# Five taps instead of two of each depthwise channel on TensorE, and three channel sums moved from VectorE to GpSimd

### Which function is being tuned?

```python
def conformer_conv(x, w_in, b_in, conv_w, conv_b, ln_g, ln_b, w_out, b_out):
    a, g = jnp.split(x @ w_in + b_in, 2, axis=-1)
    h = a * jax.nn.sigmoid(g)
    h = lax.conv_general_dilated(
        h, conv_w[:, None, :].astype(h.dtype), window_strides=(1,),
        padding=[(CONV_KERNEL - 1, 0)],
        dimension_numbers=("NWC", "WIO", "NWC"),
        feature_group_count=D_MODEL) + conv_b
    h = jax.nn.silu(layer_norm(h, ln_g, ln_b))
    return h @ w_out + b_out

def squared_relu_mlp(x, w1, w2):
    return jnp.square(jax.nn.relu(x @ w1)) @ w2

def second_block(x, ...):
    for i in range(DEPTH):
        ...
        h = rms_norm_2(x, mix_norm[i])
        y = conformer_conv(h, ...)
        x = x + y
        x = x + squared_relu_mlp(rms_norm_2(x, mlp_norm[i]), mlp_w1[i], mlp_w2[i])
    return x
```

### What does the change do?

NPE goes from 2 to 5: three more taps of each second-half channel become matmuls with diagonal matrices, and VectorE is left 26 of the 31. Three sums over the second half's channel tiles (of squares for the first norm, of Yh, of the squared deviations) go from VectorE to GpSimd. The taps of channels 2, 3 and 4 on TensorE, and with them ScalarE's copies and diagonals, stand earlier, those sums' matmuls after whole blocks, VectorE's taps are dealt out anew, and two panels are split earlier.

```diff
--- before.py
+++ after.py
@@ -94,7 +94,7 @@
 
 
 CUT = 700
-NPE = 2
+NPE = 5
 TILES = (0, 7, 1, 6, 2, 5, 3, 4)
 ATT = 0.49
 
@@ -2667,20 +2667,11 @@
             e.wait_ge(*src_by(kc))
             e.tensor_tensor(sgt[h], src(0) if kc == 1 else sgt[h], src(kc), OP.add).then_inc(*g_e.up(key, h, kc))
 
-    def part_dve(e, key, h, kc, src_by, src, free):
-        if kc == 1:
-            e.wait_ge(*free)
-            e.wait_ge(*src_by(0))
-        else:
-            e.wait_ge(*v_e.by("part", key, h, kc - 1))
-        e.wait_ge(*src_by(kc))
-        e.tensor_tensor(sgt[h], src(0) if kc == 1 else sgt[h], src(kc), OP.add).then_inc(*v_e.up("part", key, h, kc))
-
     def added_pe(e, key, h):
         ap, waits = ring.take((key, h), (v_e, key, h))
         for w in waits:
             e.wait_ge(*w)
-        e.wait_ge(*(g_e.by(key, h, 7) if key == "sum3" else v_e.by("part", key, h, 7)))
+        e.wait_ge(*g_e.by(key, h, 7))
         e.matmul(ap, ones, sgt[h], start=True, stop=True).then_inc(*t_e.up(key, h, 7))
 
     def sums_pe(e, key, src_by, src, kcs=range(8)):
@@ -2698,7 +2689,7 @@
         for kc in kcs:
             e.wait_ge(*(v_e.by("x1", 2, kc) if h else v_ff.by("x", 10, kc)))
             if kc >= 2:
-                e.wait_ge(*(v_e.by("part", "sum2", 1, max(kc - 2, 1)) if h else g_e.by("sum2", 0, max(kc - 2, 1))))
+                e.wait_ge(*g_e.by("sum2", h, max(kc - 2, 1)))
             e.activation(tq[h][kc % 2], xT[:, kc, hs(h)], AF.Square).then_inc(*a_e.up("sq2", h, kc))
             if kc == 0:
                 e.wait_ge(*(t_e.by("x1", 1, 7) if h else t_ff.by("u", 21, 1)))
@@ -2707,9 +2698,6 @@
     def root_act(e, key, h):
         e.wait_ge(*v_e.by(*key))
         e.activation(rsh[h], rsh[h], AF.Sqrt).then_inc(*a_e.up("sqrt", *key))
-
-    def sum2_dve(e, kc):
-        part_dve(e, "sum2", 1, kc, lambda k: a_e.by("sq2", 1, k), lambda k: tq[1][k % 2], v_e.by("u", 0, 7))
 
     def first_lo_dve(e, h, kcs):
         for kc in kcs:
@@ -2739,7 +2727,7 @@
                                  stop=kc == 7 and q == 2)
                 if kc == 7:
                     m.then_inc(*t_e.up(*key))
-        e.wait_ge(*(v_e.by("part", "sum2", 1, 7) if h else g_e.by("sum2", 0, 7)))
+        e.wait_ge(*g_e.by("sum2", h, 7))
         e.matmul(ap, ones, sgt[h], start=True, stop=True).then_inc(*t_e.up("sum2", h, 7))
         in_pe(e, h, 1)
 
@@ -2806,7 +2794,7 @@
             i, before = dg_of(n)
             if before >= 0:
                 e.wait_ge(*t_e.by("tap", before))
-            if h == 1 and ch == 3 and k == 0:
+            if h == 1 and ch == 1 and k == 0:
                 e.wait_ge(*v_e.by("u", 1, 7))
             e.activation(dg[i][:, :], ident, AF.Copy, scale=vec("a_conv_w", 31 * ch + on_dve(h, ch) + k)).then_inc(*a_e.up("dg", n))
 
@@ -2855,8 +2843,6 @@
     def fill_dve(e, n):
         for ch, q in TAPS_B[done["B"]:done["B"] + n]:
             tap_dve(e, 1, ch, q)
-            if ch and q == on_dve(1, ch) - 1:
-                part_dve(e, "mu", 1, ch, lambda k: v_e.by("taps", 1, k), lambda k: Yh[1][:, k, :], last_tap(1, 7))
         done["B"] += n
 
 
@@ -2925,8 +2911,8 @@
                 for k in range(2):
                     half_pe(e, ("co", h, n + k), (v_e, "co", h, n + k), weights(i, 8), 128 * k, Gh[h], range(8))
             last_use[i] = (t_e, ("co", h, n + 1))
-            if h == 0 and n == 0:
-                taps_pe(e, 1, 1)
+            if h == 0 and n in (0, 4):
+                taps_pe(e, 1, 1 + n // 4)
             if n and h == 0:
                 sums_pe(e, ("sum3", h), lambda kc: a_e.by("sq3", h, kc), lambda kc: tl_[kc % 2], (n - 2, n - 1))
 
@@ -2986,8 +2972,6 @@
         else:
             for k in range(2):
                 half_pe(e, ("m", h, b, k), (a_e, "r", h, b, k), W, 128 * k, Gh[h], range(8))
-                if h == 0 and b == 13 and k == 0:
-                    added_pe(e, "mu", 1)
                 if h == 0 and b == 15 and k == 0:
                     added_pe(e, "sum3", 1)
         last_use[p] = (t_e, ("m", h, b, 1))
@@ -3021,8 +3005,6 @@
         e.wait_ge(*v_e.by("lo4", h, b, 1))
         for n in range(8):
             half_pe(e, ("x", h, b, n), (v_e, "x", h, b, n), W, 128 * n, (aHh[b % 2], aLh[b % 2]), range(2))
-            if h == 0 and b == 12 and n == 5:
-                added_pe(e, "var", 1)
         last_use[p] = (t_e, ("x", h, b, 7))
 
     def back_dve(e, h, b, n):
@@ -3044,14 +3026,19 @@
         in_pe(e, 1, 7)
         taps_pe(e, 1, 0)
         co_pe(e, 0)
-        taps_pe(e, 1, 2)
+        for ch in range(3, 5):
+            taps_pe(e, 1, ch)
         last_pe(e, 0)
-        for ch in range(3, 8):
+        for ch in range(5, 8):
             taps_pe(e, 1, ch)
         for b in range(16):
             up_pe(e, 0, b)
             if b:
                 back_pe(e, 0, b - 1)
+            if b == 12:
+                added_pe(e, "mu", 1)
+            if b == 13:
+                added_pe(e, "var", 1)
             if b == 14:
                 co_pe(e, 1)
         back_pe(e, 0, 15)
@@ -3075,26 +3062,23 @@
         in_dve(e, 0, 0)
         in_dve(e, 0, 1)
         for ch in range(2, 8):
-            ahead_dve(e, 12 - ch % 2)
+            ahead_dve(e, 10)
             in_dve(e, 0, ch)
         for g in range(3):
             for n in range(8):
-                ahead_dve(e, 3 if g == 2 else 7 - n % 2)
+                ahead_dve(e, 4 if g == 2 else 6)
                 rest_dve(e, g, n)
                 if g == 2 and n:
                     first_lo_dve(e, 1, range(n - 1, n))
-                if g == 2 and n > 1:
-                    sum2_dve(e, n - 1)
         first_lo_dve(e, 1, range(7, 8))
-        sum2_dve(e, 7)
         mean_dve(e, ("sum2", 1), 1, 1e-6)
         recip_dve(e, ("sum2", 1), 1)
         e.wait_ge(*v_e.by("rs", "sum2", 1))
         for ch in range(4):
-            ahead_dve(e, (0, 8, 12, 12)[ch])
+            ahead_dve(e, (0, 8, 10, 10)[ch])
             edge_dve(e, ch)
             in_dve(e, 1, ch)
-        ahead_dve(e, 12)
+        ahead_dve(e, 10)
         edge_dve(e, 4)
         in_dve(e, 1, 4)
         ahead_dve(e, len(TAPS_A))
@@ -3107,10 +3091,10 @@
         mean_dve(e, ("var", 0), 0, 1e-6)
         recip_dve(e, ("var", 0), 0)
         norm_dve(e, 0)
+        panel_dve(e, CO + 1)
         edge_dve(e, 7)
         for ch in range(4):
             silu_lo_dve(e, 0, ch)
-        panel_dve(e, CO + 1)
         gate_dve(e, 1, 7)
         for ch in range(4, 8):
             silu_lo_dve(e, 0, ch)
@@ -3122,19 +3106,18 @@
                 co_panel(panel_dve, e, 0, n // 2)
             fill_dve(e, 6 if n < 6 else 2)
         mean_dve(e, ("sum3", 0), 0, 1e-6)
-        fill_dve(e, 1)
+        co_panel(panel_dve, e, 0, 3)
         recip_dve(e, ("sum3", 0), 0)
         scaled_dve(e, 0, 0)
         for kc in range(8):
             if kc < 7:
                 scaled_dve(e, 0, kc + 1)
             scaled_lo_dve(e, 0, kc)
-        co_panel(panel_dve, e, 0, 3)
         for b in range(16):
             fill_dve(e, 2)
-            if 2 <= b < 13:
+            if 2 <= b < 14:
                 panels_after(panel_dve, e, UIX[f"md{b - 2}"])
-            fill_dve(e, 4)
+            fill_dve(e, 2)
             up_dve(e, 0, b)
             if b == 14:
                 panels_after(panel_dve, e, UIX["mu14"])
@@ -3151,10 +3134,7 @@
                 if b == 15 and 3 <= n < 7:
                     scaled_lo_dve(e, 1, n - 3)
             if b == 12:
-                panels_after(panel_dve, e, UIX["md11"])
                 sub_dve(e, 1)
-                for ch in range(1, 8):
-                    part_dve(e, "var", 1, ch, lambda k: a_e.by("sqy", 1, k), lambda k: sqy(1, k), t_e.by("mu", 1, 7))
             if b == 13:
                 panels_after(panel_dve, e, UIX["md12"])
                 mean_dve(e, ("var", 1), 1, 1e-6)
@@ -3218,15 +3198,22 @@
             last_act(e, 0, n + 1)
             if n == 0:
                 y_act(e, 1, 1)
-            for ch in ((3, 4), (5, 6), (7,), ())[n // 2]:
-                taps_act(e, 1, ch)
-        y_act(e, 1, 2)
+                taps_act(e, 1, 3)
+            if n == 2:
+                taps_act(e, 1, 4)
+            if n == 4:
+                y_act(e, 1, 2)
+                taps_act(e, 1, 5)
+            if n == 6:
+                taps_act(e, 1, 6)
+        co_panel(panel_act, e, 0, 3)
         root_act(e, ("sum3", 0), 0)
-        co_panel(panel_act, e, 0, 3)
+        for ch in range(3, 7):
+            y_act(e, 1, ch)
+        taps_act(e, 1, 7)
         for kc in range(8):
             scaled_act(e, 0, kc)
-        for ch in range(3, 8):
-            y_act(e, 1, ch)
+        y_act(e, 1, 7)
         for b in range(16):
             up_act(e, 0, b)
             if b == 14:
@@ -3259,6 +3246,9 @@
 
     def late_pool(e):
         added_pool(e, "sum2", 0, lambda kc: a_e.by("sq2", 0, kc), lambda kc: tq[0][kc % 2])
+        added_pool(e, "sum2", 1, lambda kc: a_e.by("sq2", 1, kc), lambda kc: tq[1][kc % 2], v_e.by("u", 0, 7))
```

(2 more changed lines are left out.)

### What did one profiled run look like?

One profiled execution on the slowest core, in us unless ns is written; L12 is line 12 of the kernel. 1 busy time (PEld: TensorE's weight loads), 2 busy tenths in 40 slices (PEclk: granted clock), 3 DMA queues, 4 the chain that ended last, 5 costly groups with the idle time before them and its releaser, 6 DMA issues.

```text
span 3121.4 us, 52257 instructions
## 1 busy us (share of the span) xinstructions
PE 3047.4 (98%) x21972; PEld 2482.2 (80%) x21972; DVE 2038.7 (65%) x3118; ACT 1126.4 (36%) x1667; POOL 410.6 (13%) x467
## 2 busy tenths in 40 slices
PE   7999999899999999999999999999999999999999
PEld 7887887677777777888888888888776888788887
DVE  5666554477777675546556555698789999664454
ACT  5222334566666553223222222200144333433332
POOL 0232442011110001402221221100000000100000
PEclk9999999999999999999999999999999999999999
DMA  4333666223232223425545553566511223223222
GB/s 153 122 136 102 218 225 208 66 76 91 75 94 77 80 93 114 155 81 211 194 189 202 198 195 146 229 248 252 201 68 68 94 95 108 90 88 121 107 94 81
DMA packets 121754, 424.98 MB, mean 136 GB/s; under 512 B 15536, under 2 KB 41776, under 8 KB 94128
## 3 DMA queue, kind: packets, MB, share of 16 engines
q1 hardware_dynamic: 86880, 295.26, 26.9%
q0 software_dynamic: 34640, 126.37, 11.0%
HBM read 311.48 MB, written 110.10 MB: 135 GB/s over the span
## 4 chain that ended last, share of the span: by engine, by line
PE 82%; DVE 10%; ACT 3%; issue 2%; POOL 1%; DMA 1%; SPq 0%; DVEq 0%; ACTq 0%; POOLq 0%
PE ps L2645 29%; PE ps L321 15%; PE ps L505 8%; PE ps L2453 4%; PE ps L1795 3%; PE ps L2355 3%; PE ps L1818 2%; DVE Yh L2846 2%; PE ps L1422 2%; PE ps L1806 2%; PE ps L2169 1%; PE ps L1028 1%; PE ps L1438 1%; PE ps L1382 1%; DVE wlo L297 1%
## 5 line engine op out<-in xcount | busy, mean ns | idle before, releaser
L293 ACT ACTIVATE whi<-raw 128x2048 fp32r<-128x2048 f32 x131 | 250.4, 1911 | 385.9 <-PE ps L2645 189.8
L297 DVE TENSOR_TENSOR wlo<-raw,whi 128x2048 fp32r<-128x2048 f32 x131 | 300.7, 2295 | 87.3 <-ACT whi L293 86.9
L2846 DVE SCALAR_TENSOR_TENSOR Yh<-uT,vc,Yh 128x512 f32<-128x512 f32 x472 | 335.6, 747 | 4.0
L2645 PE MATMUL ps<-Hh,whi 128*128 128x512 f32 x1024 | 317.1, 391 | 0.6 <-DVE wlo L297 0.6
L2645 PEld LDWEIGHTS ps<-Hh,whi 128*128 128x128 f32 x1024 | 192.1, 188 | 42.7 <-issue 1.9
L321 PE MATMUL ps<-Hhi,whi 128*128 128x512 f32 x672 | 206.9, 389 | 0.0
L321 PE MATMUL ps<-Hlo,whi 128*128 128x512 f32 x672 | 206.9, 389 | 0.0
L321 PE MATMUL ps<-Hhi,wlo 128*128 128x512 f32 x672 | 206.8, 389 | 0.0
L2645 PE MATMUL ps<-aHh,whi 128*128 128x512 f32 x512 | 199.7, 390 | 0.1
L2645 PE MATMUL ps<-Hh,wlo 128*128 128x512 f32 x512 | 199.2, 389 | 0.0
L2645 PE MATMUL ps<-aHh,wlo 128*128 128x512 f32 x512 | 199.2, 389 | 0.0
(11 more groups left out here) (417 smaller groups left out, 6394.4 us busy)
## 6 DMA issues: line engine op xcount, KB each, us to landing
raw<-in_panels SPq DMA_DIRECT2D x131, 1024.0 KB, 4.8
whi<-sph SPq DMA_DIRECT2D x28, 1024.0 KB, 4.8
wlo<-spl SPq DMA_DIRECT2D x28, 1024.0 KB, 6.9
rwf<-F POOLq DMA_DIRECT2D x16, 1280.0 KB, 6.5
sraw<-in_panels POOLq DMA_DIRECT2D x40, 512.0 KB, 4.4
sph<-shi POOLq DMA_DIRECT2D x40, 512.0 KB, 4.5
spl<-slo POOLq DMA_DIRECT2D x40, 512.0 KB, 5.2
L<-rwf SPq DMA_DIRECT2D x16, 1024.0 KB, 6.4
```

What stands on the lines that cost most here:

```text
L293: e.activation(whi[i % 2][:, :], raw_of(i)[:, :], AF.Copy).then_inc(*a_hi.up(i))
L297: e.tensor_tensor(wlo[i % 2][:, :], raw_of(i)[:, :], whi[i % 2][:, :].bitcast(F32), OP.subtract).then_inc(*v_lo.up(i))
L2645: m = e.matmul(ap, W[wi][:, kc, n0:n0 + 128], mov[mi][:, kc, :], start=x == 0 and q == 0, stop=x == len(kcs) - 1 and q == 2)
L2846: e.scalar_tensor_tensor(out=to, in0=x, scalar=w, in1=to, op0=OP.mult, op1=OP.add).then_inc(*v_e.up(*key))
```

### What were the times without the change?

| what | before |
|---|---|
| median of 3 runs | 3122.95 us (3119.88 to 3123.17) |
| the profiled execution | 3123.17 us, span 3121.4 us |
| TensorE busy | 3047.4 us, 98% |
| VectorE busy | 2038.7 us, 65% |
| ScalarE busy | 1126.4 us, 36% |
| GpSimd busy | 410.6 us, 13% |
| chain that ended last | TensorE 82%, VectorE 10%, ScalarE 3% |
| taps by VectorE, three-operand form (L2846) | 472 instructions, 335.6 us, 747 ns each |
| partial sums by VectorE (L2677) | 21 instructions, 14.6 us |

### What did the forecast say?

TensorE was taken to bound the kernel until the second half's depthwise convolution, VectorE's taps and splits from about 2302 to 2401 us. Terms: 21.6 - 9 - 3 + 1 = 10.6 us slower, about 3133.5 us; range 3122 to 3144 us.

### Faster or slower?

New time over old: 1.0077, so slower.

The changed kernel takes 3145.51 us, the median of 6 runs (3138.07 to 3157.67), against 3123.05 us (3119.88 to 3124.53, 6 runs) before: a ratio, over all runs, of 1.0077, 95% interval 1.0058 to 1.0096. It is slower by 22.5 us, where 10.6 us were forecast.

What follows compares the result with a forecast made beforehand.

Steps and rivals of the forecast that it cites:

- The work moved: Second half's depthwise convolution: 24 taps move from VectorE to TensorE at 0.90 us each, adding 21.6 us of TensorE work.
- What idle time would hide in the output projection: TensorE, short of work from 2320 to 2360 us, would hide an estimated 9 us of the added taps.
- VectorE's fewer fill taps around the first back blocks: Between 2366.2 and 2401.4 us, about four fewer fill taps on VectorE would save some 3 us.
- The first half's taps bunched behind the fourth channel: 22 instead of 7 taps behind the fourth channel delay the mean's subtraction a few us; 1 us charged.
- The late norm: Second half's layer norm: GpSimd's longer sums or late normalisation might open a new wait, making it slower; no size given.
- The rival: VectorE, relieved, closes most of a 13.2 us gap, idle time holds all 24 taps: near 3116 us; chance of faster 0.10.

### Why was the prediction too low?

**The main cause.** The kernel is slower because 24 taps went to the engine that had almost no free time. On TensorE a tap took 0.858 us, 24 of them 20.6 us, and only a part of that fell into idle time. With two taps a channel on TensorE again, and nearly all else of the change kept, the time fell from 3145.5 to 3129.1 us, 6 to 7 us over the kernel before; the stretch from the first of these taps on fell by 14.7 of the 17.7 us that the change had added to it, and its part up to the first up block was as short as before (71.4 against 71.6 us).

**Direction: right.** The forecast was slower, for this reason, at 3133.5 us within 3122 to 3144 us. The time is 3145.5 us, above the range, and the loss of 22.5 us is twice that forecast. The work moved was priced at 21.6 us, 0.90 us a tap, from passes that ran partly at a lower clock; it was 20.6 us.

**What idle time would hide in the output projection: too much.** The forecast had 9 us hidden there. From the first diagonal matmul to the first up block the time rose from 71.6 to 86.9 us, 15.3 us for 20.6 us of added work, so 5.3 us were hidden on balance, 3.7 us less. Of the 122 matmuls that the forecast counted at 0.23 us in 40 us, 24 were passes of taps and sums, 0.43 us each, which leaves some 7 us of slack, an estimate from these counts. Before, a wait of 4.0 us, one of 0.4 us and 2.3 us at a lower clock behind the long one made up most of the slack, and all were filled. But two waits came up that the forecast had not counted: 0.8 us for a PSUM bank and 1.2 us for the last channel's diagonal matrix, which ScalarE built only after copying earlier channels.

**VectorE's fewer fill taps around the first back blocks: near in size, in part by luck.** Forecast 3 us won; measured 3.8 us from the first up block to the second back block (48.3 to 44.5 us). But the reading under it was wrong. The forecast saw two up blocks and 13.2 us of gap between 2366.2 and 2401.4 us; three blocks ran there, two up blocks and the first back block, and TensorE waited only 2.5 us, as its timeline before shows:

```profile
2401.36 0.73 PE L2645 MATMUL ps<-Gh,whi 128*128 128x512 f32 x2 [2.46 <-DVE wlo L297]
```

That wait fell by 2.1 us, and the block behind it took 11.2 instead of 12.8 us, as the clock no longer fell there (before it was granted at 0.73 from 2400 to 2405 us). With two taps a channel on TensorE again, and so the old number of fill taps, 2.0 of the 3.8 us were still won, so the fewer taps account for about half; what won the rest was not separated.

**The first half's taps bunched behind the fourth channel: little loss.** The forecast charged 1 us. Counted from the first matmul of the first half's mean, the first diagonal matmul came after 37.0 instead of 36.5 us, 0.5 us later.

**The late norm: the step that failed.** The forecast charged nothing for the sums and matmuls of the second half's layer norm; it named a new wait there as a danger, with no price. From the second back block to the second half's output projection the time rose from 276.8 to 283.1 us, 6.3 us. The changed order set three things in a row: the mean's matmul 5.4 us earlier in TensorE's program, VectorE's last tap behind the sixth instead of the third of eight additions of its step, and the split of the next back block's panel behind the mean's subtraction instead of in front of it. TensorE waited 4.0 us at the matmul and 0.9 us at the split, and the up block between them took 12.5 instead of 10.9 us at a lower granted clock (0.72 in 5 us); the wait ahead of the output projection fell by 0.9 us. With two taps a channel on TensorE the last tap stood behind the fourth addition, and the wait at the matmul was 1.5 us; its place was not varied by itself. Moving the matmul alone won nothing (3144.7 us): the wait went to the split, 7.8 us. Sums on VectorE alone left the wait at 3.3 us and the stretch at 282.9 us: without GpSimd's additions beside it the subtraction took 4.9 instead of 9.3 us, but VectorE's own additions, 5.0 us, then stood ahead of the split. Matmul and split as before cut the stretch by 3.4 us, and the sums on VectorE as well gave all of it back (276.5 us). So by these single profiles about half of this loss is the order and half the sums on GpSimd, and what the sums cost shows only when the order is put back. In both runs with the order as before the second half's output projection then took 1.6 us longer at a lower granted clock, which takes back part of what was won.

Of the 7.1 us by which the loss in the two profiles (17.7 us) exceeds the forecast (10.6 us), this step makes 6.3 us and the smaller idle time 3.7 us; the other terms came out some 3 us lower than forecast.

**The rival.** The strongest way to the other side was that VectorE, freed of taps and sums, would close most of a 13.2 us gap around the first back blocks, and that all taps would fit into idle time. That gap was not there: TensorE waited 2.5 us in it before. What was won around it is 3.8 us, and idle time hid 5.3 of the taps' 20.6 us.

**What stays open.** The two profiled executions differ by 18.0 us, 17.7 us of it behind the first tap, the timed medians by 22.5 us, with an interval of about 18 to 30 us. The profiled execution of the changed kernel, 3141.1 us, was 4.4 us faster than its median. Executions of one kernel spread that far: 23 of the changed kernel lie between 3138 us at a mean granted clock of 0.996 and 3161 us at 0.989, 17 of the kernel before between 3115 us at 0.997 and 3135 us at 0.991. So the 4.5 us between the profiles and the medians need no further cause in the change, but they are not traced to one either. For the other kernels the stretch and the ratio agree within some 3 us. The time up to the first of these taps differed by up to 8.4 us between eight profiles; from the first matmul of L321, at 1407 to 1415 us, to the first tap all eight agree within 0.6 us, so the difference arises ahead of that, where all are alike and the granted clock fell at different places (0.95 from 900 to 1000 us in the slowest, 0.98 in the changed kernel). Why it fell there is not settled.

### What carries over to other kernels?

Work moved off a half-idle engine is priced by the engine that receives it: count its pitch there, subtract only the idle time that lies where the work lands, and then look for the new waits that its suppliers (here diagonal matrices and PSUM banks) bring. Where a wait is the end of a fixed row of steps, follow the row to its last user before moving one step: here the matmul moved and the loss stayed, because the split of a panel stood behind the same row. A panel that TensorE needs next should be split before a long elementwise step, not behind it: with the matmul moved, that alone shortened the stretch by 6.9 us (286.6 to 279.7 us). And a chain of waits that runs through VectorE does not say that TensorE is idle beside it: here three blocks ran in what was read as two blocks and a gap.

### What did the runs show of the hardware?

GpSimd's additions made VectorE's instructions on the same memory longer. Eight subtractions of 128x512 took 4.9 us without them and 9.2 to 9.3 us while GpSimd added; single taps rose from 0.75 to as much as 1.79 us, and six GpSimd additions took 11.4 us beside the subtractions and the split behind them, 1.9 us each on average, against 1.26 to 1.30 us alone. So the 21 additions, 14.6 us on VectorE, were not simply taken off it. The Trainium skill says in "SBUF — State Buffer", section "Who interferes with whom", that a VectorE instruction with two inputs in SBUF contends with a GpSimd instruction that reads SBUF; the trace agrees, with 9.3 against 4.9 us.

A wait of TensorE can cost more than its length. Before the change four passes behind the 4.0 us wait took 4.19 us instead of 1.88 us, at a granted clock of 0.61 to 0.71; with the mean's matmul alone moved, the granted clock around the end of the 7.8 us wait was 0.50, the 1.2 GHz level, and the block behind it took 2.4 us longer. It was not so behind every wait: ahead of the second half's output projection 1.95 us of waiting left the block at 11.2 us in the changed kernel, while 1.92 us did bring 12.8 us with the mean's matmul moved.
